# A three-block model on one core: the third mixer with its norm divided out behind the matmuls, its key choice taken in single steps beside other work, and its projections beside the heads

**Profiler page.** The page is one execution under the profiler, slowest core; times in us unless marked ns, Lnnn a source line. Parts: engine busy times, 40 slices in busy tenths (PEclk is TensorE's granted clock), DMA queues, the critical chain, the costliest instruction groups (busy, mean ns, idle before and its releaser), DMA issues.

```text
span 3284.3 us, 34036 instructions
## 1 busy us (share of the span) xinstructions
PE 2971.5 (90%) x13952; PEld 2375.4 (72%) x13952; DVE 1304.6 (40%) x2066; ACT 1080.3 (33%) x1626; POOL 1241.9 (38%) x1040
## 2 busy tenths in 40 slices
PE   7999878978889999899989999999779639799998
PEld 6888656677767888788868887878557316588886
DVE  3321244643444320446134432354231674446631
ACT  3222345511143222333233332234232313344422
POOL 5544522421034545445432333333433002255553
PEclk9999999989999999999989999999888769799999
DMA  3222211100012222222211122322111002122222
GB/s 141 90 99 88 83 45 63 69 26 1 1 46 83 90 91 97 82 103 94 99 58 58 58 104 69 92 78 77 64 52 61 13 5 71 51 90 90 103 84 83
DMA packets 39899, 234.43 MB, mean 71 GB/s; under 512 B 4280, under 2 KB 4408, under 8 KB 19392
## 3 DMA queue, kind: packets, MB, share of 16 engines
q1 hardware_dynamic: 37248, 224.66, 19.7%
q10 hardware_dynamic: 2496, 7.59, 0.8%
HBM read 227.96 MB, written 4.28 MB: 71 GB/s over the span
## 4 chain that ended last, share of the span: by engine, by line
PE 82%; DVE 10%; ACT 4%; POOL 2%; issue 1%; DMA 1%; SPq 0%; ACTq 0%; POOLq 0%; DVEq 0%
PE bank L356 80%; PE bank L374 2%; POOL slot_lo L342 1%; DVE sel L2523 1%; DVE top L2521 1%; DVE x L587 1%; ACT slot_hi L330 1%; DVE h_lo L573 0%; DVE y L585 0%; POOL acc L1911 0%; ACT vT L866 0%; DVE den L2407 0%; DVE st L1055 0%; DVE S L2669 0%; DVE st L2671 0%
## 5 line engine op out<-in xcount | busy, mean ns | idle before, releaser
L342 POOL TENSOR_TENSOR slot_lo<-slot,slot_hi 128x512 fp32r<-128x512 f32 (+2 forms) x968 | 1150.0, 1219 | 1725.7 <-ACT slot_hi L330 1725.7
L356 PE MATMUL bank<-h_hi,slot_hi 128*128 128x512 f32 x1520 | 619.0, 407 | 69.0 <-DVE h_lo L573 27.7
L356 PE MATMUL bank<-h_lo,slot_hi 128*128 128x512 f32 x1520 | 603.2, 397 | 0.0
L356 PE MATMUL bank<-h_hi,slot_lo 128*128 128x512 f32 x1520 | 603.0, 397 | 0.0
L330 ACT CAST slot_hi<-slot 128x1024 fp32r<-128x1024 f32 (+2 forms) x484 | 426.8, 931 | 527.7 <-PE bank L356 520.8
L356 PEld LDWEIGHTS bank<-h_hi,slot_hi 128*128 128x128 f32 x1520 | 292.3, 192 | 145.9 <-issue 54.8
L356 PE MATMUL bank<-xs_hi,slot_hi 128*128 128x512 f32 x896 | 368.0, 411 | 12.6 <-DVE xs_lo L573 12.4
L356 PE MATMUL bank<-xs_hi,slot_lo 128*128 128x512 f32 x896 | 352.7, 394 | 0.0
L356 PE MATMUL bank<-xs_lo,slot_hi 128*128 128x512 f32 x896 | 351.4, 392 | 0.0
L356 PEld LDWEIGHTS bank<-h_hi,slot_lo 128*128 128x128 f32 x1520 | 291.7, 192 | 63.8
L356 PEld LDWEIGHTS bank<-h_lo,slot_hi 128*128 128x128 f32 x1520 | 292.2, 192 | 62.0 <-issue 3.4
(11 more groups left out here) (413 smaller groups left out, 3744.8 us busy)
## 6 DMA issues: line engine op xcount, KB each, us to landing
slot<-in_wstream SPq DMA_DIRECT2D x158, 1024.0 KB, 4.8
slot<-in_wstream SPq DMA_DIRECT2D x48, 704.0 KB, 3.9
slot<-in_wstream SPq DMA_DIRECT2D x35, 512.0 KB, 3.5
group_natural<-O ACTq DMA_DIRECT2D x1, 2112.0 KB, 13.5
O<-group_natural ACTq DMA_DIRECT2D x4, 528.0 KB, 10.6
x<-in_x SPq DMA_DIRECT2D x2, 1024.0 KB, 10.0
skew<-bias_by_distance ACTq DMA_DIRECT2D x1, 2048.0 KB, 8.2
out_x<-x SPq DMA_DIRECT2D x2, 1024.0 KB, 4.4
```

The source lines that it names most:

```text
L342: ins = pool.tensor_tensor(self.slot_lo[n % 2][:, piece], self.slot[n % 2][:, piece], self.slot_hi[n % 2][:, piece].bitcast(F32), ALU.subt ...
L356: return self.pe.matmul(out, w, rhs, start=start, stop=stop, skip_group_check=True)
```

**Starting point.**

| | before |
|---|---|
| median of 3 runs | 3282.38 us (3281.75 to 3286.2) |
| the profiled execution: its own time, its span | 3285.66 us, 3284.3 us |
| TensorE matmul busy | 2971.5 us, 90% |
| VectorE busy | 1304.6 us, 40% |
| ScalarE busy | 1080.3 us, 33% |
| GpSimd busy | 1241.9 us, 38% |
| mean granted TensorE clock | 0.949 of full speed |
| chain that ended last | TensorE 82%, VectorE 10%, ScalarE 4% |

**Reference program.**

```python
def rms_norm(x, g):
    y = x * lax.rsqrt(jnp.mean(x * x, axis=-1, keepdims=True) + EPS)
    return y * g

# end of block 2:  x = layer_norm(DN_ALPHA * x + y, ln_g[1], ln_b[1])
def third_block(x, ...):
    h = rms_norm(x, norm_mix)
    z = h @ w_in
    (m_q, m_k, m_v, m_o, m_i, m_f, a_q, a_k, a_v, i_q, i_k, i_w) = split_cols(z, IN_SIZES)
    qk = silu(causal_dwconv(concatenate([m_q, m_k]), conv_w, conv_b))
    m_q, m_k = split(qk)
    hm = mlstm_chunkwise(m_q, m_k, m_v, m_i + i_bias, m_f + f_bias)   # 4 heads, values 128 wide
    hm = sigmoid(m_o) * rms_norm(hm, mlstm_norm)
    ha = dsa_attention(a_q, a_k, a_v, i_q, rms_norm(i_k, idx_k_norm), i_w * 8 ** -0.5, rel_bias)
    x = x + concatenate([hm, ha]) @ w_out
    ...                                            # feed-forward, final norm

# dsa_attention, 8 heads, blocks of 128 queries:
    score = sum_h relu(i_q[h] @ i_k * 64 ** -0.5) * i_w[h]       # causal
    _, idx = lax.top_k(score, 128)
    logits = (a_q @ a_k[idx]) * 64 ** -0.5 + rel_bias[rel_bucket(qpos - idx)]
    out = softmax(logits) @ a_v[idx]
```

**Patch.**

- Block 2's last layer norm writes the high and low parts of `x` times the norm's gain straight into the third mixer's `h`; the factor 1/rms is not applied there. It is found from sums of squares gathered on GpSimd and applied to what the matmuls give: `rstd` along the tokens where tokens lie on the free axis, `rt` (its transpose) where they lie on partitions (values, index weights, attention scores). One product with `rstd` or `rt` stands where a copy or a plain operation stood.
- The bias line, its DMA out and back and the eight bias matmuls move into block 2's output projection.
- The index projections come first; the index scores run beside the mLSTM's query and key projections; the top-128 rounds are a generator of single steps (n by n, one MAX8 and one MATCH_REPLACE8) that are pulled between VectorE's other work in scores, values and heads.
- The gate projection and the first attention pair's projections run beside the heads; the sigmoid gate is applied to the four heads at once.
- A head's next scores are issued ahead of the products of this one, and a head's norm is finished within the next head.
- The mixer's output is split into parts tile by tile within the attention, and the output projection starts on each tile as it comes.

```diff
@@ -101,13 +101,12 @@
         pairs("w_in_b_2", 3 * D, 8)
         pairs("w_out_b_2", 0, KT)
     if 3 in blocks:
+        plan.append([[("w_in_3", k * P, P, 3592, 64, 0), ("w_in_3", k * P, P, 3592, 64, 0, 64)] for k in range(KT)]
+                    + tiles("w_in_3", [(3656, 8)]))
+        pairs("w_in_3", 3080, 4)
         pairs("w_in_3", 0, 4)
+        plan.append(tiles("w_in_3", [(1536, 4), (1540, 4)]))
         pairs("w_in_3", 512, 8)
-        plan.append(tiles("w_in_3", [(1536, 4), (1540, 4)]))
-        plan.append(tiles("w_in_3", [(3656, 8)]))
-        plan.append([[("w_in_3", k * P, P, 3592, 64, 0), ("w_in_3", k * P, P, 3592, 64, 0, 64)]
-                     for k in range(KT)])
-        pairs("w_in_3", 3080, 4)
         qkv("w_in_3", 1544, 2056, 2568, 4)
         pairs("w_out_3", 0, KT)
...
@@ -1871,23 +1877,29 @@
         self.mm(self.bank[6][:], self.c("ones"), b["y"][:, KT - 1, :], False, True).then_inc(*s["summed"].mark(tag, "mean"))
         self.pe_rms(tag, b["post"])
 
-    def act_layer_norm(self, tag, l, b, parts=None):
+    def act_layer_norm(self, tag, l, b, parts, gain=None, pre=None):
 
         act, s = self.act, self.s
         self.act_rms(tag, b["y"], b["post"], 1e-5, lambda n: s["normed"]((tag, "centred"), n))
         for k in range(KT):
             act.wait_ge(*s["normed"](tag, k))
             act.activation(self.x[:, k, :], b["y"][:, k, :], ACT.Identity, bias=self.col("ln_b_2", 8 * l + k)).then_inc(*s["moved"].mark((tag, "x"), k))
-            if parts:
-                act.wait_ge(*s["moved"].latest())
-                self.act_part(tag + "x", parts, k)
-
-    def dve_layer_norm(self, tag, l, b, parts=None):
+            act.wait_ge(*s["moved"].latest())
+            self.act_part(tag + "x", parts, k, gain)
+            if k == 0 and pre:
+                self.act_slot()
+            if pre:
+                self.act_square("m3pre", pre, k, self.x[:, k, :], "pool_gathered")
+
+    def dve_layer_norm(self, tag, l, b, parts, gain=None, beside=()):
+
         dve, s, y, rstd = self.dve, self.s, b["y"], b["post"]["rstd"]
         for k in range(KT):
             dve.wait_ge(*s["projected"](tag, k))
             dve.scalar_tensor_tensor(y[:, k, :], self.x[:, k, :], ALPHA, self.bank[2 * (k % 2)][:], ALU.mult, ALU.add).then_inc(
                 *s["added"].mark(tag, k))
...
@@ -2193,20 +2205,25 @@
         self.pe_pool_mixer()
         self.pe_dilated()
         self.pe_parts_ready("do")
-        self.pe_pairs("do", self.dl["parts"], KT, lambda u: self.s["added"]("do", u - 2) if u >= 2 else None)
+        units = lambda *u: self.pe_pairs("do", self.dl["parts"], u, lambda u: self.s["added"]("do", u - 2) if u >= 2 else None)
+        units(0, 1)
+        self.pe_line()
+        units(2, 3, 4, 5)
+        self.pe_bias(range(4))
+        units(6, 7)
+        self.pe_bias(range(4, 8))
         self.pe_layer_norm("do", self.dl)
 
     def block2_act(self):
         self.act_pool_mixer()
         self.act_dilated()
-        for _ in range(KT // 2):
-            self.act_slot()
-        self.act_layer_norm("do", 1, self.dl)
+        self.act_line(self.act_slot)
+        self.act_layer_norm("do", 1, self.dl, self.l3["h"], "norm_mix_3", self.l3["pre"])
 
     def block2_dve(self):
         self.dve_pool_mixer()
         self.dve_dilated()
-        self.dve_layer_norm("do", 1, self.dl)
+        self.dve_layer_norm("do", 1, self.dl, self.l3["h"], "norm_mix_3", {1: self.dve_line})
...
+    def act_line(self, slot):
+        act, s, b = self.act, self.s, self.ds
+        line = self.nc.dram_tensor("bias_by_distance", (8, 640), F32, kind="Internal").ap()
+        act.dma_start(b["rb"][:], self.dram["rel_bias"]).then_inc(*s["rb_in"].mark())
+        act.dma_start(b["bucket"][:], self.passing("bucket")).then_inc(*s["bucket_in"].mark())
+        slot()
+        slot()
+        act.wait_ge(*s["dve_step"]("line"))
+        act.dma_start(line, b["line"][0:8, :]).then_inc(*s["line_out"].mark())
+        act.wait_ge(*s["line_out"]())
+        act.dma_start(b["skew"][:], bass.AP(line.tensor, 0, [[1, P], [640, 8], [1, T]])).then_inc(*s["skew_in"].mark())
+        slot()
+        self.act_bias(range(4))
+        slot()
...
+    def pe_select_inputs(self):
+        pe, s, b, h, pre = self.pe, self.s, self.se, self.l3["h"], self.l3["pre"]
+        n, hi, lo = self.pe_slot()
+
+        def query(u, slot, k):
+            m, hi, lo = slot
+            if k == 0:
+                pe.wait_ge(*(s["moved"]("qi", u - 2) if u >= 2 else s["moved"]("bias", 4) if u else s["added"]("do", KT - 2)))
+            ins = self.project_slot(self.bank[2 - u % 2][:], hi, lo, KT * (u % 2) + k, 1, h, k, k == 0, k == KT - 1)
+            if k == KT - 1:
+                ins.then_inc(*s["projected"].mark("qi", u, also=("slot", m) if u % 2 else None))
+
+        for k in range(KT + LAG):
+            if k < KT:
+                pe.wait_ge(*s["dve_lo"]("dox", k))
+                ins = self.project_slot(self.bank[0][:], hi, lo, k, 1, h, k, k == 0, k == KT - 1)
+                if k == KT - 1:
+                    ins.then_inc(*s["projected"].mark("kx"))
+                for c in range(TT):
+                    rows = lambda part: [h[part][:, k, c * P:(c + 1) * P]]
+                    ins = self.project(self.bank[6][:, 8 * c:8 * c + 8], rows(0), rows(1), [hi[:, KT + k, 0:8]], [lo[:, KT + k, 0:8]],
+                                       k == 0 and c == 0, k == KT - 1)
+                if k == KT - 1:
+                    ins.then_inc(*s["projected"].mark("iw", also=("slot", n)))
+            if k == KT:
+                self.pe_gathered("m3pre", pre, "pool_gathered")
+                self.pe_last_square("m3pre", pre)
+            if k == LAG:
+                slot = self.pe_slot()
+            if k >= LAG:
+                for u in (0, 1):
+                    query(u, slot, k - LAG)
+        slot = self.pe_slot()
+        for k in range(KT):
+            query(2, slot, k)
+        pe.wait_ge(*s["rooted"]("m3pre"))
+        self.transposes(self.bank[7], self.l3["rstd"]).then_inc(*s["turned"].mark("rstd3"))
+        pe.wait_ge(*s["squared"]("kx"))
+        self.mm(self.bank[0][:], self.c("headones"), b["sq"][:]).then_inc(*s["summed"].mark("kx"))
+        for k in range(KT):
...
+    def dve_select_inputs(self):
+
+        dve, s, b, l3, step = self.dve, self.s, self.se, self.l3, self.s["dve_step"]
+        dve.wait_ge(*s["rooted"]("m3pre"))
+        dve.wait_ge(*s["projected"]("kx"))
+        dve.tensor_tensor(b["kx"][:], self.bank[0][:], l3["rstd"][:], ALU.mult).then_inc(*step.mark("kx bare"))
+        dve.wait_ge(*s["turned"]("rstd3"))
+        dve.tensor_copy(l3["rt"][:], self.bank[7].rearrange("p (n c) -> p n c", c=P)[:, :, 0]).then_inc(*step.mark())
+        dve.wait_ge(*step.latest())
+        dve.scalar_tensor_tensor(l3["w2"][:], l3["rt"][:], 8 ** -0.5, l3["rt"][:], ALU.mult, ALU.mult).then_inc(*step.mark())
+        dve.wait_ge(*step.latest())
+        dve.wait_ge(*s["projected"]("iw"))
+        dve.tensor_tensor(l3["iw"].rearrange("p (n e) -> p n e", e=8), self.bank[6][:, 0:8 * TT].rearrange("p (n e) -> p n e", e=8),
+                          l3["w2"][:].unsqueeze(2).broadcast_to([P, TT, 8]), ALU.mult).then_inc(*step.mark("iw"))
+        dve.wait_ge(*s["rooted"]("kx"))
+        dve.scalar_tensor_tensor(b["kx"][:], b["kx"][:], self.col("idx_k_norm_3"), b["rs"], ALU.mult, ALU.mult).then_inc(*step.mark("kx"))
...
+    def dve_select(self, rounds):
+
+        dve, s, b, step, sel, iw = self.dve, self.s, self.se, self.s["dve_step"], self.l3["sel"], self.l3["iw"]
+        for i, (n, hd) in enumerate(self.select_heads()):
+            W = (n + 1) * P
+            work, rl, weight = sel[:, n, 0:W], b["rl"][:, hd % 2, 0:W], iw[:, 8 * n + hd:8 * n + hd + 1]
+            dve.wait_ge(*s["moved"]("rl", i))
+            if hd == 0:
+                dve.tensor_scalar(work, rl, weight, 0.0, ALU.mult, ALU.add).then_inc(*s["added"].mark("i", i))
+            else:
+                dve.wait_ge(*s["added"]("i", i - 1))
+                dve.scalar_tensor_tensor(work, rl, weight, work, ALU.mult, ALU.add).then_inc(*s["added"].mark("i", i))
+            if hd == 7:
+                dve.wait_ge(*s["added"]("i", i))
+                dve.tensor_tensor(sel[:, n, n * P:W], sel[:, n, n * P:W], self.c("causal"), ALU.add).then_inc(*step.mark())
+            if hd % 2:
+                if n > 1:
+                    next(rounds)
+                yield 1
...
+    def dve_rounds(self):
+
+        dve, step, sel, top = self.dve, self.s["dve_step"], self.l3["sel"], self.l3["top"][:]
+        for n in range(1, TT):
+            work = sel[:, n, 0:(n + 1) * P]
+            for _ in range(TOPK // 8):
+                dve.wait_ge(*step.latest())
+                dve.max(top, work).then_inc(*step.mark())
+                dve.wait_ge(*step.latest())
+                dve.match_replace(work, top, work, TAKEN).then_inc(*step.mark())
+                yield
...
+    def pe_mlstm_qk(self):
```

(233 more changed lines are left out.)

513 lines of the change are left out of this document (219 added, 294 removed).

**Forecast.** No single engine bounds the changed stretch; TensorE and VectorE work stood in sequence. Its 387 us become 42 + 30 + 50 + 38 + 100 = 260, saving about 127; 6 more saved, 9 and 4 lost: -120, so 3162 us, between 3130 and 3200.

**Effect.** The kernel now needs 3.0% less time.

The kernel after takes 3185.57 us (median of four runs, 3180.27 to 3188.25), the kernel before 3282.07 us (3281.74 to 3286.2): a ratio of 0.9701, 95% interval 0.9684 to 0.9718, 97 us less. The profiled execution, the longest of the four, took 3188.25 us, with a span of 3186.9 us (before 3284.3).

The account below looks back on a forecast made before the run.

Parts of the forecast that it names:

- 48 rounds of the key choice: Key choice: work stays, one widest round still 0.70 + 0.68 us; about 21 of 48 rounds go under projections and scores.
- The norm divided out: Norm before the third mixer: its 62 us shrink by about 20, as index projections start on the parts as they come.
- The projections beside the heads: Heads with some 40 us of projections beside them: about 100 us, each head near 20 us on either engine, plus waits.
- The index projections: Third mixer's start, from 2344: 42 + 30 us stand first in the 260 us sum.
- Scores beside query and key projections: Index scores together with the query and key projections: put at 50 us.
- gates and values: Stretch of values and gates ahead of the heads: put at 38 us.
- the bias work in block 2's projection: Bias matmuls and line moved into block 2's projection: about 9 us come back as cost.
- attention and what follows: Attention to output projection: the wait for output parts saves 6 us; parts and products in the attention cost 4 us.
- The stated way to lose: Heads: a fixed order makes each wait for rounds and projections in turn, 55 us per head, ending at 3290 us; slower 0.02.
- 31 us stretch: Bias and first attention projections behind the heads: leaves the path whole, projections go beside the heads, DMA wait vanishes.

**Why the prediction was right, and where its sum was off.**

The forecast was 3162 us in a range of 3130 to 3200, and the time is 3185.57: direction and mechanism right, the gain 97 us where 120 were forecast.

**The main cause.** The 48 rounds of the key choice, 57 us of VectorE's time, used to stand on the path while TensorE had little to do. In the kernel before, 42 of them stood in one piece within the third head, and TensorE was busy for 16 of these 54 us (the row gives the length, the busy time and count of TensorE matmul, weight load, VectorE, ScalarE and GpSimd, the granted TensorE clock, the busy share of the DMA engines and GB/s):

```profile
2609.40:2663.50 54.10, 15.96 (x28) 6.71 (x26) 51.38 (x132) 3.87 (x9) 0.00 (x0) 0.56 0.00 0
```

Pulled one by one between VectorE's other work, they fall into its waits. With all rounds in one piece behind the heads and all else kept, the kernel took 50 us more (ratio 0.9854 instead of 0.9701): half of the gain. In the heads, 27 of them cost next to nothing where no projections run beside: the period of a head is 20.4 us with them and 20.3 without. With the projections beside, they cost 4 us over three heads.

**The norm divided out.** The forecast said that the norm's 62 us shrink by about 20, since the index projections start before the root is known. With TensorE made to wait for that root, the kernel took 22 us more. Right in mechanism and size.

**The projections beside the heads.** The forecast took the stretch of the heads for about 100 us, "each near 20 us on either engine", so that seven projections, about 38 us, would ride along. It took 113 us, 117 with the gating. This step is a mis-sized term. A bare head is a chain of 20.3 us in which TensorE is busy for nearly two thirds of the time (54.6 of 86.5 us over the four), with waits cut into short pieces; with 9.5 us of projections in it a head takes 26 us, so only some 4 of each 9.5 hide. With the projections ahead of the heads the kernel took only 7 us more, about the size of the uncertainty. With rounds behind and projections ahead at once it took 69 us more, 12 above the sum of the two, with an uncertainty of about 10. So projections and rounds seem to compete, and the projections to be worth more (18 us) where no rounds stand in the way; the periods of the heads say the same (27.3 us with both, 26.0 with the projections alone).

**The index projections.** The forecast gave norm and index projections 42 + 30 = 72 us; they took 91. Mis-sized too, above all the 30: where TensorE was made to wait for the root, so that nothing else held it up at the start, it still took 60.3 us from the first index projection to the first score. The first 36.8 of these were without a gap at a clock of 0.51; at full clock they would have been about 19 (an estimate, 36.8 x 0.51). The forecast named no price for the clock there and none for the 96 matmuls of 8 columns. Without 84 of those (which makes the index weights other ones) the stretch was 8 to 9 us shorter in the traces, though the whole kernel only 2 us, which can't be told from none. About 10 us of the miss are left, and not settled; the lower clock and the wait for the parts of `x` are both in them, and no run kept the clock up.

**The smaller terms.** Scores beside query and key projections took 54 us (50 forecast), gates and values 30 (38), the bias work in block 2's projection put off the layer norm's sum by 5.6 us (9), attention and what follows gave 7.3 us (2). Together with 19 in the index projections and 17 in the heads: 4 - 8 - 3.4 - 5.3 + 18.6 + 17 = 23, the distance from -120 to -97. The 5.6 us are the least sure of these: the same mark lies between 1.3 and 5.6 us behind that of the kernel before in six traces whose work up to there is the same.

**The stated way to lose**, heads of 55 us each in a fixed order that waits in turn, didn't come: the longest period was 29.6 us. No run tried the bias at its old place; that its 31 us stretch with a DMA wait of about 10 us left the path is read from the traces alone. Nor did a run take back the new order within a head (the next scores issued ahead, the norm finished in the next head). The last head of the kernel before took 30.8 us from one reciprocal to the next, with six rounds (7.5 us) in it, so between 23 and 31 without (an estimate: the rounds may have filled a wait), against 20.3 for a bare head after. The runs that took one thing back account for 50, 22 and 7 of the 97 us; these two share the 18 or so that are left with the smaller terms.

**What to carry to other kernels.**

A long serial job on one engine (here a top-k) is worth cutting into its smallest steps and pulling them between the other work of that engine; here that was next to free (20.4 instead of 20.3 us a head) while VectorE had waits to fill, and cost a little (4 us over three heads) once the projections had filled the head as well. Filling the waits of TensorE pays by their length and their place, not by their sum: here a chain kept it busy nearly two thirds of the time in short turns, and of the work laid beside it less than a third was hidden (11 of 37 us). Before giving a stretch its length, count its small matmuls too, at the clock that the stretch gets.

**What the runs showed of the hardware.**

TensorE's granted clock went to its lower level (1.2 GHz, 0.50) in streams of matmuls of 8 columns though the engine showed no gap. In the kernel before, these thin matmuls run from 2492.07 to 2509.7, behind a long stretch of wide ones; the idle 1.3 us of the third row lie behind them:

```profile
2459.00:2495.00 36.00, 36.00 (x175) 30.36 (x176) 2.15 (x4) 9.47 (x13) 14.88 (x15) 1.00 0.17 59
2495.00:2499.00 4.00, 4.00 (x22) 4.00 (x22) 0.00 (x0) 0.00 (x0) 0.80 (x2) 0.53 0.50 174
2499.00:2511.00 12.00, 10.66 (x50) 10.57 (x50) 1.26 (x3) 0.00 (x0) 0.00 (x0) 0.50 0.08 31
```

With filler matmuls in TensorE's waits ahead, it was at its upper level when the thin matmuls began at 2392.4, and at the lower one from 2395.3, and with TensorE waiting for the norm's root first, it stayed at 0.51 for 37 us of gapless work that mixed thin and wide ones. The thin ones are not needed for the lower level: with 84 of the 96 left out it was 0.50 from 2377.1 to 2397.3, behind a wait of 4.7 us and with 8.4 us of waits inside. The Trainium skill, in "TensorE: Matmul & The Clock Gate", section "Part 1: The HAM clock gate", says that the throttled clock is the default and that activity releases it. By that rule the clock should fall behind waits, as it did without the thin matmuls and does in the heads below; that it also fell, or stayed low, in stretches whose rows show no gap, all of them with the thin matmuls in them, the trace shows and no run here explains.

In the first three heads of the kernel after, the wait of about 3 us under the reciprocal was followed by 8 to 10 us of work partly at the lower clock (0.84, 0.65 and 0.79 on the mean). The second: the wait, the work behind it and the next:

```profile
2575.20:2578.40 3.20, 0.20 (x1) 0.00 (x0) 3.13 (x2) 0.00 (x0) 0.00 (x0) 0.86 0.00 0
2578.40:2587.00 8.60, 8.19 (x15) 4.03 (x15) 5.36 (x11) 5.32 (x9) 0.00 (x0) 0.65 0.01 3
2587.00:2601.70 14.70, 14.70 (x57) 10.06 (x58) 10.69 (x21) 2.81 (x7) 3.26 (x4) 1.00 0.10 36
```

From 2523.5 to 2637.8 TensorE is busy for 97.6 us at a mean clock of 0.88, so at full clock the same work would be busy for an estimated 12 us less (97.6 x 0.12). How much of that the heads would gain no run shows.
